# Latent attention: a pair of heads side by side with unsplit fp32 probabilities, in place of single heads with split ones

## The chip, the core and the metric

The kernel runs on one core of a Trainium2 chip. The metric is the time of one execution on the device, in microseconds (us), less is better. The engines are TensorE (PE, its weight loads PEld), VectorE (DVE), ScalarE (ACT), GpSimd (POOL) and SyncE (SP), whose queue issues most transfers.

## The reference, cut to what matters

Two transformer blocks in a row. The change is in the second one, in its latent attention: 16 heads, 1024 queries and 1280 keys (256 of a context, 1024 of the sequence). A head's queries and keys have 64 dimensions of their own and 32 rotated ones (the keys' rotated part is common to all heads), its values 64.

```python
q = (rms_norm_2(cq, q_norm_w) @ w_q_up).reshape(b, l, N_ATTN_HEADS, QK_NOPE_DIM + QK_ROPE_DIM)
kv = (rms_norm_2(ckv, kv_norm_w) @ w_kv_up).reshape(b, l, N_ATTN_HEADS, QK_NOPE_DIM + V_HEAD_DIM)
...
s = (jnp.einsum("bqhd,bkhd->bhqk", q_nope, k_nope)
     + jnp.einsum("bqhr,bkr->bhqk", q_rope, k_rope)) * ATTN_SCALE
p = jax.nn.softmax(s.astype(jnp.float32), axis=-1).astype(v.dtype)
return jnp.einsum("bhqk,bkhd->bqhd", p, v)
```

## The kernel before

All data is fp32. A product in full precision is made in one of two ways. A plain fp32 matmul shows as two records on PE. A split one turns each operand into a high part (type fp32r, made by a cast) and a low part (the rest, by a subtraction) and takes three fp32r matmuls, high by high, high by low and low by high, each one record.

The stage works through 32 units: for each of the 8 pairs of heads, first the even and then the odd head, each with two halves of 512 queries. A unit has 10 steps, one for each 128 keys. In a step PE computes the scores transposed (keys on partitions, 512 queries along the row) with three fp32r matmuls (L3348 to L3350); ACT takes the exponential (L3420) and casts the high part of the probabilities (L3424); POOL subtracts the low part (L3291); and three steps later PE multiplies probabilities by values, again with three matmuls (`pv`, L3361 to L3363). The values carry 64 columns of ones beside the head's 64, so the softmax's denominators come out of the same products.

The maximum of each query must be known before the scores. PE therefore computes "row scores" (queries on partitions) of the next unit in one pass with the high parts, 4 groups of 128 queries (`row_scores`, L3319, three matmuls of 512, 512 and 256 columns into PSUM banks 0 to 2); DVE reduces each group (`maxima`, L3448) before PE may write the next one. `turn` (L3331) transposes the four columns of maxima with matmuls against the identity, and DVE writes them negated as one more row of the queries (L3457, L3459), opposite a row of ones in the keys.

The projections of the next pair (`PairProjections`) are plain fp32 matmuls in 8 groups, put between the steps of the pair's last two units: three of keys (L1493; 256, 512, 512 columns), two of queries (L1497), three of values (L1502). ACT copies each from PSUM bank 3 into `Kt`, `Q` and the value tiles; the high and low parts of keys and queries are made once for each head or unit by ACT (L3398, L3408) and POOL (L3265, L3275). DVE divides at a unit's end: `normalise` takes the reciprocal of the denominators (L3467) and multiplies (L3468). All orders are written out by hand as loops over units and steps; each engine works its queue in order and waits on semaphores. SP only loads the weights of the next pairs (L1480).

Of the kernel before, what the change touches and what calls it, by code (L numbers as in the profile page):

```python
# [7 lines left out]
AX = mybir.AxisListType  # L8
# [4 lines left out]
P = 128  # L13
# [1441 lines left out]
class PairProjections:  # L1455
# [4 lines left out]

    def __init__(self, k, n, cqT, ckvT, krT, qr, Q, Kt, V, v_raw, wts):
        self.k, self.n = k, n
        self.cqT, self.ckvT, self.krT, self.qr, self.Q, self.Kt, self.V, self.wts = cqT, ckvT, krT, qr, Q, Kt, V, wts
        self.v_raw = v_raw
        self.sems = k.sems("pair_weights_in0", "pair_weights_in1", "pair_products", "pair_out", "rope_placed",
                           "rows_zeroed", "rows_set", "values_high", "values_low")
        self.w_in = self.sems[0:2]
        self.ready, self.out, self.placed, self.zeroed, self.rows_set, self.v_high, self.v_low = self.sems[2:]

    def uses(self, pv_done, q_high, q_low, k_high, k_low, pv_before):  # L1470

        self.pv_done, self.q_high, self.q_low, self.k_high, self.k_low = pv_done, q_high, q_low, k_high, k_low
        self.pv_before = pv_before
# [9 lines left out]
    def products(self, pe, p, g):  # L1483
# [4 lines left out]
        if p or g:  # L1488
            pe.wait_ge(self.out, 8 * p + g)
        if g < 3:  # L1490
            t0, tn = ALL_BLOCKS[g]
            for c in range(2):
                mm = pe.matmul(ps[:, 3, 0:tn], wk[:, c, :], ckvT[:, c, t0:t0 + tn], start=(c == 0), stop=(c == 1))  # L1493
        elif g < 5:
            b = g - 3
            for c in range(3):
                mm = pe.matmul(ps[:, 3, :], wq[:, c, :], cqT[:, c, b * HALF:(b + 1) * HALF],  # L1497
                               start=(c == 0), stop=(c == 2))
        else:
            for t in range(4 * (g - 5), min(4 * (g - 4), NT)):  # L1500
                for c in range(2):
                    mm = pe.matmul(ps[:, 3, (t % 4) * P:(t % 4 + 1) * P], ckvT[:, c, t * P:(t + 1) * P],  # L1502
                                   wv[:, c, :], start=(c == 0), stop=(c == 1))
        mm.then_inc(self.ready, 1)

    def evacuate(self, act, p, g):
        ps, Q, Kt, vh = self.k.ps, self.Q, self.Kt, self.V[p % 2][0]
        act.wait_ge(self.ready, 8 * p + g + 1)
        if g < 3:
            t0, tn = ALL_BLOCKS[g]  # L1510
            if g == 0 and p:
                act.wait_ge(self.k_high, 2 * p)
                act.wait_ge(self.k_low, 2 * p)
            act.copy(Kt[0][0:64, t0:t0 + tn], ps[0:64, 3, 0:tn])
            act.copy(Kt[1][64:128, t0:t0 + tn], ps[64:128, 3, 0:tn]).then_inc(self.out, 1)
        elif g < 5:
            cols = slice((g - 3) * HALF, (g - 2) * HALF)
            if g == 3 and p:
                act.wait_ge(self.q_high, 4 * p)
                act.wait_ge(self.q_low, 4 * p)  # L1520
            act.copy(Q[0][0:64, cols], ps[0:64, 3, :])
            act.copy(Q[1][64:128, cols], ps[64:128, 3, :]).then_inc(self.out, 1)
        else:
            t0 = 4 * (g - 5)
            n = min(4, NT - t0)
            if g == 5 and p >= 2:
                act.wait_ge(self.pv_done, self.pv_before(p - 1))
            src = ps[:, 3, 0:n * P].rearrange("p (t e) -> p t e", t=n)
            if p or g > 5:
                act.wait_ge(self.v_low, 3 * p + g - 5)  # L1530
            else:
                act.wait_ge(self.rows_set, 1)
            act.copy(self.v_raw[:, 0:n, :], src)
            act.copy(vh[:, t0:t0 + n, 0:HD], src[:, :, 0:HD])
            act.copy(vh[:, t0:t0 + n, 2 * HD:3 * HD], src[:, :, HD:2 * HD]).then_inc(self.out, 1)

    def values_low(self, pool, p, g):

        t0 = 4 * (g - 5)
        n = min(4, NT - t0)  # L1540
        vh, vl = self.V[p % 2]
        if p == 0 and g == 5:
            pool.wait_ge(self.rows_set, 1)
        pool.wait_ge(self.out, 8 * p + g + 1)
        for a, b in ((0, 0), (HD, 2 * HD)):
            ins = pool.tensor_tensor(vl[:, t0:t0 + n, b:b + HD], self.v_raw[:, 0:n, a:a + HD],
                                     vh[:, t0:t0 + n, b:b + HD].bitcast(F32), ALU.subtract)
        ins.then_inc(self.v_low, 1)
        pool.wait_ge(self.v_low, 3 * p + g - 4)

    def wait_bank(self, pe, u):

        p = u // 4
        issued = 8 * (p + 1) + (5 if u % 4 == 3 and p + 1 < self.n else 0)
        pe.wait_ge(self.out, issued)

    def wait_values(self, pe, p):
        if p == 0:
            pe.wait_ge(self.rows_set, 1)
        pe.wait_ge(self.out, 8 * (p + 1))  # L1560
        pe.wait_ge(self.v_low, 3 * (p + 1))

    def wait_keys(self, engine, p):
        if p == 0:
            engine.wait_ge(self.rows_set, 1)
        engine.wait_ge(self.out, 8 * p + 3)

    def wait_queries(self, engine, p):
        engine.wait_ge(self.placed, p + 1)
        engine.wait_ge(self.out, 8 * p + 5)  # L1570

    def place_rope(self, pool, p):
# [7 lines left out]
        pool.wait_ge(self.placed, p + 1)  # L1580

    def constant_rows(self, dve):

        Q, Kt, V, krT = self.Q, self.Kt, self.V, self.krT
        dve.memset(Q[1][32:64, :], 0.0)
        dve.tensor_copy(Kt[0][64:96, :], krT[0:RD, :])
        dve.tensor_copy(Kt[1][0:32, :], krT[0:RD, :])
        dve.memset(Kt[0][96:97, :], 1.0)
        v_raw = self.v_raw
        dve.memset(v_raw[:, 0, 0:HD], 1.0)  # L1590
        dve.memset(v_raw[:, 1, 0:HD], 0.0).then_inc(self.v_high, 1)
        dve.wait_ge(self.v_high, 1)
        for high, low in V:
            dve.tensor_copy(high[:, :, HD:2 * HD], v_raw[:, 0:1, 0:HD].to_broadcast([P, NT, HD]))
            dve.tensor_copy(low[:, :, HD:2 * HD], v_raw[:, 1:2, 0:HD].to_broadcast([P, NT, HD]))
        dve.memset(Kt[1][32:64, :], 0.0).then_inc(self.zeroed, 1)
        dve.wait_ge(self.zeroed, 1)
        dve.memset(Kt[1][32:33, :], 1.0).then_inc(self.rows_set, 1)

# [1618 lines left out]
def latent_attention(k, units, lay, scale, pairs):  # L3218
# [3 lines left out]
    NPT, NPR, LAG = 2, 4, 3  # L3222
    kh = [lay(f"k_high{i}", [P, T], F32R) for i in range(2)]
    kl = [lay(f"k_low{i}", [P, T], F32R) for i in range(2)]
    qh = [lay(f"q_high{i}", [P, HALF], F32R) for i in range(2)]
    ql = [lay(f"q_low{i}", [P, HALF], F32R) for i in range(2)]
    prh = [lay(f"probs_high{i}", [P, HALF], F32R) for i in range(NPR)]
    prl = [lay(f"probs_low{i}", [P, HALF], F32R) for i in range(NPR)]
    mx = [lay(f"mx{i}", [P, 4]) for i in range(2)]
    rec = lay("rec", [P, HALF])  # L3230
    pt = [pairs.krT[:, i * HALF:(i + 1) * HALF] for i in range(NPT)]
    (k_high, k_low, k_low_half, q_high, q_low, s_ready, maxed, turned, row_high, row_set, st_ready, exped, probs_high,
     probs_low, pv_done, chain, normed) = sems = k.sems(
        "k_high", "k_low", "k_low_half", "q_high", "q_low", "row_scores", "row_maxed", "max_turned", "max_row_high", "max_row_set",
        "scores", "exped", "probs_high", "probs_low", "pv", "dve_chain", "normed")
    U, KEYS = len(units), T // P
    NQ = HALF // P
    pairs.uses(pv_done, q_high, q_low, k_high, k_low, lambda p: KEYS * 4 * p)
    sems = sems + pairs.sems

    def groups_at(u, i):

        if u // 4 + 1 < pairs.n and u % 4 >= 2:
            at = {0: 0, 1: 1, 3: 2, 5: 3, 7: 4} if u % 4 == 2 else {1: 5, 3: 6, 5: 7}
            if i in at:
                return [(u // 4 + 1, at[i])]
        return []

    with nc.Block() as block:
        @block.sync  # L3250
        def _(sp):
            pairs.load(sp, 2, pairs.n)
            k.ws.load_until(sp, k.ws.taken)

        @block.gpsimd
        def _(pool):
            def keys_low(kid, piece):
                w = units[2 * kid]
                a, b = w["rows_max"]
                s = slice(piece * (T // 2), (piece + 1) * (T // 2))  # L3260
                if piece == 0:
                    pool.wait_ge(k_high, kid + 1)
                    if kid >= 2:
                        pool.wait_ge(st_ready, KEYS * 2 * (kid - 1))
# [682 lines left out]
```

## Time and profile before

| | us |
|---|---|
| median of 3 runs (4696.46 to 4703.23) | 4699.39 |
| profiled execution, first to last instruction | 4695.5 |
| PE busy, matmul records | 4111.1 |
| DVE busy | 2792.6 |
| ACT busy | 2189.2 |
| POOL busy | 1031.8 |

The profiled execution's own time is its span of 4695.5 us and the few us of launch around it that no engine's record shows; the median of the runs is 3.9 us above that span. The stage of the change is some 760 us of the span, from about 2357 to 3125 us. A stage before it (`query_rope`) and one after it (the next projection) are untouched. Durations of matmul records overlap: a record lasts until its results are written, while the next one has already begun, so the distance from start to start is what a matmul costs in a row of them.

### The profile page before, as it was taken

To read this page: it belongs to the slowest core of one execution; us is meant where nothing else is said; L and a number is where in the kernel's file an instruction comes from. 1 tells how busy PE (TensorE), PEld (TensorE's weight loads), DVE (VectorE), ACT (ScalarE), POOL (GpSimd) and SP (SyncE) were. 2 spreads that over 40 slices of the span, in tenths; PEclk is the share of its full clock that TensorE was granted. 3 is DMA by queue.
4 is the path that set the end of the run, shared out by engine and by line. 5 is a ranking of instruction groups with operands and counts; after the bars stand their busy time and mean duration, and the time that the engine had idled before them with its cause. 6 is when DMAs were issued, how large, how long until landed. Compare 5 with 4: busy or idle time off the path is not lost. (4 is left out here: it accounts for less than half of the span.)

```text
span 4695.5 us, 58650 instructions
## 1 busy us (share of the span) xinstructions
PE 4111.1 (88%) x21924; PEld 3153.4 (67%) x21924; DVE 2792.6 (59%) x4053; ACT 2189.2 (47%) x3990; POOL 1031.8 (22%) x1172
## 2 busy tenths in 40 slices
PE   7989788988989987987879999969979897999898
PEld 5765577876765666665647666657756676888686
DVE  4745557966655557866544544544876564565555
ACT  4532245445532346444446666644544353444344
POOL 0001002620001000610047777740037000110100
PEclk8989899988999999997989999989989898999999
DMA  4100012655100011023000000022000543111243
GB/s 166 37 14 1 30 49 93 220 194 170 37 19 0 12 58 63 2 91 101 27 5 9 5 5 5 1 82 59 27 6 1 201 149 90 40 51 54 73 147 139
DMA packets 182477, 296.98 MB, mean 63 GB/s; under 512 B 45290, under 2 KB 111082, under 8 KB 182196
## 3 DMA queue, kind: packets, MB, share of 16 engines
q1 hardware_dynamic: 181636, 293.02, 18.3%
q8 instruction: 177, 2.90, 0.2%
q14 instruction: 104, 0.85, 0.1%
q0 software_dynamic: 416, 0.05, 0.0%
q10 hardware_dynamic: 144, 0.15, 0.0%
HBM read 262.17 MB, written 31.03 MB: 62 GB/s over the span
## 5 line engine op out<-in xcount | busy, mean ns | idle before, releaser
L500 DVE TENSOR_TENSOR x_low<-buf_a,x_high 128x1280 fp32r<-128x1280 f32 (+4 forms) x384 | 376.4, 980 | 434.2 <-ACT x_high L469 431.0
L469 ACT CAST x_high<-buf_a 128x1280 fp32r<-128x1280 f32 (+4 forms) x384 | 327.7, 853 | 572.5 <-PE ps L528 492.1
L526 PE MATMUL ps<-x_high,w_high 128*128 128x512 f32 (+1 forms) x1344 | 499.1, 371 | 103.3 <-DVE w_low L504 98.4
L527 PE MATMUL ps<-x_low,w_high 128*128 128x512 f32 (+1 forms) x1344 | 487.0, 362 | 0.0
L528 PE MATMUL ps<-x_high,w_low 128*128 128x512 f32 (+1 forms) x1344 | 486.6, 362 | 0.0
L3291 POOL TENSOR_TENSOR probs_low<-kr_t,probs_high 128x512 fp32r<-128x512 f32 x320 | 411.6, 1286 | 179.9 <-ACT probs_high L3424 119.3
L2993 PE MATMUL ps<-w_high,x_high 128*128 128x512 f32 x896 | 365.2, 408 | 95.9 <-DVE w_low L2836 92.1
L3448 DVE TENSOR_REDUCE mx<-ps 128x1 f32<-128x1280 f32 x128 | 190.9, 1492 | 323.3 <-PE ps L3319 322.7
L526 PEld LDWEIGHTS ps<-x_high,w_high 128*128 128x128 f32 x1344 | 261.4, 195 | 175.0 <-DVE x_low L500 116.4
L2994 PE MATMUL ps<-w_low,x_high 128*128 128x512 f32 x896 | 359.0, 401 | 0.0
L2995 PE MATMUL ps<-w_high,x_low 128*128 128x512 f32 x896 | 358.7, 400 | 0.0
L2836 DVE TENSOR_TENSOR w_low<-w,w_high 128x1024 fp32r<-128x1024 f32 x170 | 208.0, 1224 | 197.1 <-ACT w_high L2949 197.0
L2949 ACT CAST w_high<-w 128x1024 fp32r<-128x1024 f32 x170 | 178.4, 1049 | 262.9 <-PE ps L2995 255.9
L2102 PE MATMUL ps<-x_high,w_high 128*128 128x512 f32 x704 | 278.1, 395 | 12.7 <-DVE w_low L2198 12.7
L528 PEld LDWEIGHTS ps<-x_high,w_low 128*128 128x128 f32 x1344 | 261.1, 194 | 38.8
L527 PEld LDWEIGHTS ps<-x_low,w_high 128*128 128x128 f32 x1344 | 261.8, 195 | 33.0
L526 PE MATMUL ps<-w_high,x_high 128*128 128x512 f32 (+2 forms) x608 | 220.4, 363 | 72.4 <-DVE w_low L504 68.8
L2104 PE MATMUL ps<-x_high,w_low 128*128 128x512 f32 x704 | 279.6, 397 | 0.0
L2103 PE MATMUL ps<-x_low,w_high 128*128 128x512 f32 x704 | 278.7, 396 | 0.0
L2993 PEld LDWEIGHTS ps<-w_high,x_high 128*128 128x128 f32 x896 | 173.8, 194 | 146.8 <-issue 110.9
L2194 DVE TENSOR_TENSOR x_low<-attn_t,x_high 128x512 fp32r<-128x512 f32 x176 | 145.4, 827 | 202.8 <-ACT x_high L2147 192.8
L3420 ACT ACTIVATE kr_t<-ps 128x512 f32<-128x512 f32 x320 | 191.6, 599 | 133.7 <-PE ps L3350 71.6
(433 smaller groups left out, 9487.7 us busy)
## 6 DMA issues: line engine op xcount, KB each, us to landing
w<-in_w_out SPq DMA_DIRECT2D x26, 2048.0 KB, 8.9
w<-in_w_mod SPq DMA_DIRECT2D x24, 2048.0 KB, 9.2
w<-in_w_down SPq DMA_DIRECT2D x15, 2048.0 KB, 7.9
w<-in_w_in SPq DMA_DIRECT2D x26, 1024.0 KB, 5.1
w<-in_w_up SPq DMA_DIRECT2D x22, 1024.0 KB, 7.6
w<-in_w_in SPq DMA_DIRECT2D x7, 2048.0 KB, 8.8
x<-in_x SPq DMA_DIRECT2D x16, 512.0 KB, 9.2
scratch_branches<-buf_b SPq DMA_DIRECT2D x4, 1280.0 KB, 6.0
```

What stands on the lines that cost most here:

```text
L469: act.copy(xh[i % NX][:, 0:s["tn"]], x_of(s)).then_inc(x_high, 1)
L500: dve.tensor_tensor(xl[i % NX][:, 0:s["tn"]], x_of(s), xh[i % NX][:, 0:s["tn"]].bitcast(F32), ALU.subtract).then_inc(x_low, 1)
L526: pe.matmul(g["out"], lhs[0][:, :], rhs[0][:, :], start=(s["kk"] == 0), stop=False)
L527: pe.matmul(g["out"], lhs[0][:, :], rhs[1][:, :], start=False, stop=False)
L528: mm = pe.matmul(g["out"], lhs[1][:, :], rhs[0][:, :], start=False, stop=s["last"])
L2102: pe.matmul(o, wh[w % NW][:, c], xh[x % NX][:, :], start=(kk == 0), stop=False)
L2103: pe.matmul(o, wh[w % NW][:, c], xl[x % NX][:, :], start=False, stop=False)
L2104: mm = pe.matmul(o, wl[w % NW][:, c], xh[x % NX][:, :], start=False, stop=(kk == KD - 1))
L2993: pe.matmul(o, a[:, t], wh[i % NW][:, c], start=(s["kk"] == 0), stop=False)
L2994: pe.matmul(o, a[:, t], wl[i % NW][:, c], start=False, stop=False)
L2995: mm = pe.matmul(o, b[:, t], wh[i % NW][:, c], start=False, stop=s["last"])
L3291: pool.tensor_tensor(prl[g % NPR][:, :], pt[g % NPT], prh[g % NPR][:, :].bitcast(F32), ALU.subtract).then_inc(probs_low, 1)
```

## The change

The stage works on 16 blocks instead of 32 units: a pair of heads with one half of the queries. Numbering the blocks `u` from 0, an even block is a pair's first half of the queries, an odd one its second. A block has 10 steps of 128 keys; a step has the scores of both heads (s = 0 and 1), still split.

- `pv`: the probabilities stay fp32, unsplit, and so do the values, without columns of ones. For each step there are four plain fp32 matmuls of 256 columns, each 64 output rows high: the first head writes PSUM partitions 0 to 63, the second 64 to 127, in turn. They run for two steps at once, after every even step.
- Denominators: POOL adds the probabilities of steps 0 to 7 up (`acc`), DVE those of steps 8 and 9 (`late`), and four fp32 matmuls with a tile of ones sum over the 128 partitions (`sums`), in step 2 of the next block. `normalise` runs once for a block, on 128 partitions, in step 3 of the next block.
- Maxima: `turn` and the two DVE instructions behind it go. DVE's reduction writes the negated maximum as fp32r, and SP copies each column of 128 maxima straight into the query's row, 8 transfers of 128 four-byte elements for a block. The row's low part goes.
- Row scores of the next block: 8 groups, in steps 1, 2, 3 (two), 4, 5 and 6 (two).
- Projections: groups of the next pair in an even block's steps 1, 2, 3 (keys), 5, 7 (queries) and an odd block's steps 3, 5, 7 (values). ACT writes the keys' high part straight from PSUM and DVE the low part (`keys_low`). `Kt` and the low parts of the values go. The queries' low parts move from POOL to DVE.
- PSUM: scores, projection groups and `sums` share a ring of three banks; each waits until what stood in its bank three jobs before has been read. Six probability tiles take the place of two with four split ones.

```diff
+    def keys_low(self, dve, p, g, bank):
+
+        ps, (t0, tn) = self.k.ps, ALL_BLOCKS[g]
+        dve.wait_ge(self.k_high, 3 * p + g + 1)
+        for odd in range(2):
+            rows, cols = slice(64 * odd, 64 * odd + 64), slice(t0, t0 + tn)
+            ins = dve.tensor_tensor(self.kl[p % 2][odd][rows, cols], ps[rows, bank, 0:tn],
+                                    self.kh[p % 2][odd][rows, cols].bitcast(F32), ALU.subtract)
+        ins.then_inc(self.k_low, 1)
...
+    NPT, NSB, PART = 6, 3, 2 * P
...
+    pt = [pairs.krT[:, i * HALF:(i + 1) * HALF] for i in range(2)]
+    acc = [[lay(f"acc{i}{s}", [P, HALF]) for s in range(2)] for i in range(2)]
+    late = [lay(f"late{s}", [P, HALF]) for s in range(2)]
+    rec = late[0]
...
+    U, KEYS, NQ = 2 * pairs.n, T // P, HALF // P
+    EARLY = KEYS - 2
+    ADDS = 2 * EARLY
+    STEPS = [(u, i) for u in range(U) for i in range(KEYS)]
+    ENDS = [0, 1, 2, 4, 5, 6, 8, 8, 8, 8]
+
+    def tile_no(u, i, s):
+        return 2 * (KEYS * u + i) + s
+
+    def rows_at(u, i):
+        return list(range(ENDS[i - 1] if i else 0, ENDS[i])) if u + 1 < U else []
...
     def groups_at(u, i):
 
-        if u // 4 + 1 < pairs.n and u % 4 >= 2:
-            at = {0: 0, 1: 1, 3: 2, 5: 3, 7: 4} if u % 4 == 2 else {1: 5, 3: 6, 5: 7}
-            if i in at:
-                return [(u // 4 + 1, at[i])]
-        return []
+        p = u // 2 + 1
+        at = {1: 0, 2: 1, 3: 2, 5: 3, 7: 4} if u % 2 == 0 else {3: 5, 5: 6, 7: 7}
+        return [(p, at[i])] if p < pairs.n and i in at else []
...
+    ring, jobs = {}, []
+    for g in range(8):
+        ring["group", 0, g] = len(jobs)
+        jobs.append(("group", 0, g))
+    for n, (u, i) in enumerate(STEPS):
+        for s in range(2):
+            ring[u, i, s] = len(jobs)
+            jobs.append((u, i, s))
+        for p, g in groups_at(u, i):
+            ring["group", p, g] = len(jobs)
+            jobs.append(("group", p, g))
+        if i == 2 and u:
+            ring["sum", u - 1] = len(jobs)
+            jobs.append(("sum", u - 1))
+    ring["sum", U - 1] = len(jobs)
+    jobs.append(("sum", U - 1))
+
+    def bank(*job):
+        return 3 + ring[job] % NSB
+
+    def wait_ring(pe, *job):
+        n = ring[job] - NSB
+        if n < 0:
+            return
+        if jobs[n][0] == "group":
+            pairs.wait_out(pe, *jobs[n][1:])
+        elif jobs[n][0] == "sum":
+            pe.wait_ge(inverted, jobs[n][1] + 1)
+        else:
+            pe.wait_ge(exped, tile_no(*jobs[n]) + 1)
...
         @block.sync
         def _(sp):
-            pairs.load(sp, 2, pairs.n)
-            k.ws.load_until(sp, k.ws.taken)
+            for u in range(U):
+                if u % 2 == 0 and u // 2 + 1 < pairs.n and u:
+                    pairs.load(sp, u // 2 + 1, u // 2 + 2)
+                for s in range(2):
+                    sp.wait_ge(maxed, 2 * NQ * u + NQ * (s + 1))
+                    sp.wait_ge(q_low, 2 * u + s + 1)
+                    for j in range(NQ):
+                        sp.dma_start(qh[u % 2][s][ROW[s]:ROW[s] + 1, j * P:(j + 1) * P].bitcast(F32),
+                                     mx[u % 2][:, NQ * s + j:NQ * s + j + 1].bitcast(F32)).then_inc(row_set[u % 2][s], 16)
+                if u == 0:
+                    k.ws.load_until(sp, k.ws.taken)
 
...
+            for u in range(U):
                 if u >= 2:
-                    pool.wait_ge(st_ready, KEYS * (u - 1))
-                pool.tensor_tensor(ql[u % 2][a:b, :], w["q"][a:b, :], qh[u % 2][a:b, :].bitcast(F32),
-                                   ALU.subtract).then_inc(q_low, 1)
-                pool.wait_ge(q_low, u + 1)
-
-            for g in range(5, 8):
-                pairs.values_low(pool, 0, g)
-            pairs.place_rope(pool, 0)
-            keys_low(0, 0)
-            keys_low(0, 1)
-            queries_low(0)
+                    pool.wait_ge(summed, u - 1)
+                for i in range(1, EARLY):
+                    for s in range(2):
+                        a, m = acc[u % 2][s][:, :], tile_no(u, i, s)
+                        pool.wait_ge(exped, m + 1)
+                        if i > 1:
+                            pool.wait_ge(added, n - 1)
+                        pool.tensor_tensor(a, a if i > 1 else pt[tile_no(u, 0, s) % NPT], pt[m % NPT], ALU.add).then_inc(added, 1)
+                        n += 1
+                    if i == 4 and u % 2 == 0 and u // 2 + 1 < pairs.n:
+                        pool.wait_ge(added, n)
+                        pairs.place_rope(pool, u // 2 + 1)
+                        pool.wait_ge(pairs.placed, u // 2 + 2)
+                for s in range(2):
+                    pool.wait_ge(late_done, 2 * u + s + 1)
+                    pool.wait_ge(added, n - 1)
+                    pool.tensor_tensor(acc[u % 2][s][:, :], acc[u % 2][s][:, :], late[s][:, :], ALU.add).then_inc(added, 1)
+                    n += 1
+
...
+            def pv(u, i):
+                pe.wait_ge(exped, tile_no(u, i, 1) + 1)
+                if i == 0:
+                    pe.wait_ge(pairs.v_out, 3 * (u // 2) + 3)
+                    if u >= 2:
+                        pe.wait_ge(normed, u - 1)
+                for c in range(0, HALF, PART):
+                    for s in range(2):
+                        mm = pe.matmul(ps[s * HD:(s + 1) * HD, 6 + u % 2, c:c + PART], pairs.V[u // 2 % 2][:, i, s * HD:(s + 1) * HD],
+                                       pt[tile_no(u, i, s) % NPT][:, c:c + PART], start=(i == 0 and c == 0),
+                                       stop=(i == KEYS - 1), skip_group_check=True)
+                mm.then_inc(pv_done, 1)
+
+            def sums(u):
+                pe.wait_ge(added, ADDS * (u + 1))
+                wait_ring(pe, "sum", u)
+                for c in range(0, HALF, PART):
+                    for s in range(2):
+                        mm = pe.matmul(ps[s * HD:(s + 1) * HD, bank("sum", u), c:c + PART], ones[:, :],
+                                       acc[u % 2][s][:, c:c + PART], start=(c == 0), stop=True, skip_group_check=True)
+                mm.then_inc(summed, 1)
...
+            for n, (u, i) in enumerate(STEPS):
+                for s in range(2):
+                    scores(u, i, s)
+                for p, g in groups_at(u, i):
+                    group(p, g)
+                for r in rows_at(u, i):
+                    row_scores(u + 1, r)
+                if n % 2 == 0 and n >= 2:
+                    for b in (n - 2, n - 1):
+                        pv(*STEPS[b])
+                    if i == 2 and u:
+                        sums(u - 1)
+            for b in (len(STEPS) - 2, len(STEPS) - 1):
+                pv(*STEPS[b])
+            sums(U - 1)
...
-            def turn(u):
-
-                r = units[u]["row"]
-                pe.wait_ge(maxed, NQ * (u + 1))
-                if u >= 1:
-                    pe.wait_ge(row_set, u)
-                pairs.wait_bank(pe, u)
-                for i in range(NQ):
-                    mm = pe.matmul(ps[r:r + 1, 3, i * P:(i + 1) * P], mx[u % 2][:, i:i + 1], k.ident[:, :],
-                                   start=True, stop=True)
-                mm.then_inc(turned, 1)
...
-                vh, vl = units[u]["v"](i)
-                o = ps[:, 6 + u % 2, :]
-                pe.matmul(o, vh, prh[g % NPR][:, :], start=(i == 0), stop=False)
-                pe.matmul(o, vl, prh[g % NPR][:, :], start=False, stop=False)
-                pe.matmul(o, vh, prl[g % NPR][:, :], start=False, stop=(i == KEYS - 1)).then_inc(pv_done, 1)
...
-                dve.wait_ge(turned, u + 1)
-                if u >= 2:
-                    dve.wait_ge(st_ready, KEYS * (u - 1))
-                dve.wait_ge(q_low, u + 1)
-                dve.tensor_scalar(qh[u % 2][r:r + 1, :], ps[r:r + 1, 3, :], -1.0, None, ALU.mult).then_inc(row_high, 1)
-                dve.wait_ge(row_high, u + 1)
-                dve.scalar_tensor_tensor(ql[u % 2][r:r + 1, :], ps[r:r + 1, 3, :], -1.0,
-                                         qh[u % 2][r:r + 1, :].bitcast(F32), ALU.mult, ALU.subtract).then_inc(row_set, 1)
+                dve.tensor_reduce(mx[u % 2][:, r:r + 1], src, AX.X, ALU.max, negate=True).then_inc(maxed, 1)
...
+            def add_late(u):
+                for s in range(2):
+                    a, b = (tile_no(u, EARLY + j, s) for j in range(2))
+                    dve.wait_ge(exped, b + 1)
+                    if u >= 1:
+                        dve.wait_ge(added, ADDS * u)
+                    dve.tensor_tensor(late[s][:, :], pt[a % NPT], pt[b % NPT], ALU.add).then_inc(late_done, 1)
 
             def normalise(u):
-                w = units[u]
-                a, b = (64, 0) if w["odd"] else (0, 64)
-                bank = 6 + u % 2
+                dve.wait_ge(summed, u + 1)
                 dve.wait_ge(pv_done, KEYS * (u + 1))
-                link(dve.reciprocal(rec[a:a + 64, :], ps[b:b + 64, bank, :]))
-                dve.tensor_tensor(w["out"], ps[a:a + 64, bank, :], rec[a:a + 64, :], ALU.mult).then_inc(normed, 1)
+                dve.reciprocal(rec[:, :], ps[:, bank("sum", u), :]).then_inc(inverted, 1)
+                dve.wait_ge(inverted, u + 1)
+                dve.tensor_tensor(out(u), ps[:, 6 + u % 2, :], rec[:, :], ALU.mult).then_inc(normed, 1)
                 dve.wait_ge(normed, u + 1)
 
-            for u in range(U):
-                for i in range(NQ):
-                    maxima(u, i)
-                    if i == 1 and u >= 2:
-                        normalise(u - 2)
```

Two places on PE, of a pair in the middle. Before (L3348 to L3350 are scores, L3361 to L3363 probabilities by values, L3319 row scores, L1493 a keys' projection), in the third unit of a pair:

```order
L3319 MATMUL ps<-k_high_383_23234,q_high_387_23238 128x512 x2
L3319 MATMUL ps<-k_high_383_23234,q_high_387_23238 128x256
L1493 MATMUL ps<-ckv_t_21805,wk_372_23041 128x512 x2
L3348 MATMUL ps<-q_high_386_23237,k_high_383_23234 128x512
L3349 MATMUL ps<-q_low_388_23239,k_high_383_23234 128x512
L3350 MATMUL ps<-q_high_386_23237,k_low_385_23236 128x512
L3361 MATMUL ps<-probs_high_391_23242,v_high_363_23032 128x512
L3362 MATMUL ps<-probs_high_391_23242,v_low_364_23033 128x512
L3363 MATMUL ps<-probs_low_395_23246,v_high_363_23032 128x512
```

Now, at the end of an odd block's step 2 and in step 3 (L3345 is `pv`, L3355 `sums`, L3329 to L3331 scores, L1507 a values' projection, L3316 row scores):

```order
L3345 MATMUL ps<-pt_398_23251,v_361_23030 64x256
L3345 MATMUL ps<-pt_399_23252,v_361_23030 64x256
L3355 MATMUL ps<-acc_400_23253,ones_23248 64x256
L3355 MATMUL ps<-acc_401_23254,ones_23248 64x256
...
L3331 MATMUL ps<-q_high_388_23241,k_low_382_23235 128x512
L1507 MATMUL ps<-wv_368_23037,ckv_t_21805 128x128 x8
L3316 MATMUL ps<-k_high_379_23232,q_high_385_23238 128x512 x2
L3316 MATMUL ps<-k_high_379_23232,q_high_385_23238 128x256
L3316 MATMUL ps<-k_high_379_23232,q_high_385_23238 128x512 x2
L3316 MATMUL ps<-k_high_379_23232,q_high_385_23238 128x256
```

The projection of step 3 now stands three jobs of the PSUM ring behind `sums`, and two groups of row scores follow it with nothing between them.

On DVE, an even block's steps 1 to 3 and what follows (L3444 is `maxima`, L3449 the queries' low part, L1541 `keys_low`, L3463 and L3465 `normalise`):

```order
L3444 TENSOR_REDUCE mx_394_23247<-ps 128x1
L3449 TENSOR_TENSOR q_low_392_23245<-q_360_23029,q_high_388_23241 128x512
L3463 RECIPROCAL late_404_23257<-ps 128x512
L3465 TENSOR_TENSOR attn_t_21803<-ps,late_404_23257 128x512
L1541 TENSOR_TENSOR k_low_381_23234<-ps,k_high_377_23230 64x512
L1541 TENSOR_TENSOR k_low_382_23235<-ps,k_high_378_23231 64x512
L3444 TENSOR_REDUCE mx_394_23247<-ps 128x1 x6
```

Before, DVE's queue held only maxima, the two row instructions and `normalise`; the last keys' low parts and six of the eight maxima now stand behind the reciprocal.

## Rows read from the trace of the kernel before

**Rows 1.** Busy times of a stretch: stretch, us, PE, PEld, DVE, ACT, POOL, clock, DMA, GB/s
```profile
2587.00:2679.00 92.00, 87.60 (x387) 63.25 (x387) 45.59 (x33) 60.34 (x106) 69.19 (x58) 1.00 0.02 6
```
**Rows 2.** Timeline of SP's queue: start, duration, instruction; the weights of two pairs
```profile
2761.12 0.37 SPq L1480 DMA_DIRECT2D wq<-in_wq_nope  x1
...
2852.57 0.37 SPq L1480 DMA_DIRECT2D wq<-in_wq_nope  x1
```
**Rows 3.** Groups by form, 2365 to 3125 us: count, busy, mean ns, idle before
```profile
L3291 POOL TENSOR_TENSOR probs_low<-kr_t,probs_high 128x512 fp32r<-128x512 f32 x320 | 411.6, 1286 | 179.9 <-ACT probs_high L3424 119.3 <-issue 29.9 <-POOL probs_low L3291 9.0
...
L3448 DVE TENSOR_REDUCE mx<-ps 128x1 f32<-128x1280 f32 x128 | 190.9, 1492 | 323.3 <-PE ps L3319 322.7
...
L3467 DVE RECIPROCAL rec<-ps 64x512 f32<-64x512 f32 x32 | 107.4, 3355 | 14.6 <-PE ps L3363 13.7
...
L3468 DVE TENSOR_TENSOR attn_t<-ps,rec 64x512 f32<-64x512 f32 x32 | 22.0, 689 | 1.1
```
**Rows 4.** Timeline of PE and DVE at 2702 us
```profile
2702.52 0.40 PE L3363 MATMUL ps<-probs_low,v_high 128*128 128x512 f32 x1
...
2702.76 0.74 PE L3319 MATMUL ps<-k_high,q_high 128*128 128x512 f32 x3
...
2703.33 0.40 PE L3348 MATMUL ps<-q_high,k_high 97*128 97x512 f32 x1
...
2703.53 1.49 DVE L3448 TENSOR_REDUCE mx<-ps 128x1 f32<-128x1280 f32 x1 [5.30 <-PE ps L3319]
```
**Rows 5.** Timeline of plain fp32 projections and the copy behind one
```profile
2373.11 2.84 PE L1497 MATMUL ps<-cq_t,wq 128*128 128x512 f32 x6 [1.26 <-ACT q L1522]
...
2375.99 0.58 ACT L1521 COPY q<-ps 64x512 f32<-64x512 f32 x1 [2.93 <-PE ps L1497]
...
2377.22 2.05 PE L1502 MATMUL ps<-wv,ckv_t 128*128 128x128 f32 x16 [1.26 <-ACT q L1522]
```
**Rows 6.** PE timelines of the recurrence, windows narrowing on one burst; L1052 writes 64 rows
```profile
805.54 0.28 PE L1070 MATMUL ps<-x 64*128 64x128 f32 x2
805.75 0.45 PE L1052 MATMUL ps<-v,ket 128*64 128x64 f32 x8
...
805.97 0.23 PE L1052 MATMUL ps<-v,ket 128*64 128x64 f32 x2
806.13 0.59 PE L1094 MATMUL ps<-masks,ident 128*128 128x384 f32 x1
```
**Rows 7.** Three waits of PE and the stretches after them (columns as rows 1)
```profile
3190.83 0.58 PE L526 MATMUL ps<-w_high,x_high 128*128 128x512 f32 x1 [3.54 <-DVE w_low L504]
...
3191.00:3194.50 3.50, 3.50 (x9) 2.75 (x9) 0.89 (x2) 0.00 (x0) 0.00 (x0) 0.51 0.02 5
3194.50:3200.00 5.50, 5.50 (x30) 4.61 (x30) 2.59 (x5) 2.09 (x4) 0.00 (x0) 1.00 0.00 0
...
3298.24 0.36 PE L526 MATMUL ps<-x_high,w_high 128*128 128x256 f32 x1 [2.07 <-DVE w_low L504]
...
3298.30:3303.00 4.70, 4.70 (x25) 3.89 (x26) 4.59 (x6) 0.98 (x1) 0.00 (x0) 1.00 0.00 0
...
3330.62 0.35 PE L526 MATMUL ps<-x_high,w_high 128*128 128x256 f32 x1 [2.01 <-DVE w_low L504]
...
3330.60:3334.40 3.80, 3.78 (x13) 3.25 (x14) 3.73 (x5) 0.95 (x2) 0.00 (x0) 0.55 0.00 0
```
**Rows 8.** PE timeline: the stage's first matmul, its first scores, its last scores
```profile
2356.99 1.10 PE L1493 MATMUL ps<-ckv_t,wk 128*128 128x256 f32 x4 [3.48 <-PEq L73]
...
2405.57 0.77 PE L3348 MATMUL ps<-q_high,k_high 97*128 97x512 f32 x1 [1.61 <-DVE q_low L3459]
...
3116.54 0.39 PE L3350 MATMUL ps<-q_high,k_low 128*128 128x512 f32 x1
```
**Rows 9.** Transfer issues: count, KB each, median us to landing; two made of 1024 four-byte elements
```profile
cond<-in_c SPq DMA_DIRECT2D x2, 4.0 KB, 2.7
...
gain_col<-in_mix_pre_norm POOLq DMA_DIRECT2D x1, 4.0 KB, 8.2
```

More of the change, by code:

```diff
@@ L1537, in values_low @@
[L1537 to L1549, printed above, removed]
@@ L3215, in halves, with latent_attention @@
         return [r[:, :, :, i, :] for i in range(2)]
-def latent_attention(k, units, lay, scale, pairs):
+def latent_attention(k, out, lay, scale, pairs):
     nc, ps = k.nc, k.ps
[L3222 to L3239, printed above, removed]
-    def groups_at(u, i):
-        if u // 4 + 1 < pairs.n and u % 4 >= 2:
-            at = {0: 0, 1: 1, 3: 2, 5: 3, 7: 4} if u % 4 == 2 else {1: 5, 3: 6, 5: 7}
-            if i in at:
-                return [(u // 4 + 1, at[i])]
-        return []
@@ new lines, in _, with queries_high @@
+        @block.scalar
+        def _(act):
+            def queries_high(u, s):
+                a, b = ROWS[s]
+                if u >= 2:
+                    act.wait_ge(st_ready, tile_no(u - 2, KEYS - 1, 1) + 1)
+                    act.wait_ge(q_low, 2 * (u - 2) + s + 1)
+                act.wait_ge(pairs.placed, u // 2 + 1)
+                act.wait_ge(pairs.q_out, u + 1)
+                act.copy(qh[u % 2][s][a:b, :], pairs.Q[s][a:b, u % 2 * HALF:(u % 2 + 1) * HALF]).then_inc(q_high, 1)
+            for g in range(4):
+                pairs.evacuate(act, 0, g, bank("group", 0, g))
+            act.wait_ge(rows_set, 2)
+            queries_high(0, 0)
+            queries_high(0, 1)
+            for g in range(4, 8):
+                pairs.evacuate(act, 0, g, bank("group", 0, g))
@@ L3469, in normalise @@
                 dve.wait_ge(normed, u + 1)
-            for u in range(U):
-                for i in range(NQ):
-                    maxima(u, i)
-                    if i == 1 and u >= 2:
-                        normalise(u - 2)
-                row(u)
-            for u in range(U - 2, U):
-                normalise(u)
-    k.done(sems)
+            constant_rows()
+            for g in range(3):
+                pairs.keys_low(dve, 0, g, bank("group", 0, g))
+            for r in range(2 * NQ):
+                maxima(0, r)
+                if r < 2:
+                    queries_low(0, r)
@@ new lines, in _ @@
+            for u, i in STEPS:
+                if i == 0 and u:
+                    add_late(u - 1)
+                if i == 3 and u:
+                    normalise(u - 1)
+                for p, g in groups_at(u, i):
+                    if g < 3:
+                        pairs.keys_low(dve, p, g, bank("group", p, g))
+                for r in rows_at(u, i):
+                    maxima(u + 1, r)
+                if u + 1 < U and i in (1, 2):
+                    queries_low(u + 1, i - 1)
+            add_late(U - 1)
```

374 lines of the change are left out of this document (147 added, 227 removed).

## The prediction

> **What bounds the stage now.** I read the busy times by stretch first. In the 92 us of [rows 1], one pair of heads, PE is busy 87.6, POOL 69.2, ACT 60.3, DVE 45.6, at full clock: the stage is PE's. The weight loads of two pairs lie 91.5 us apart [rows 2], which is what a pair costs. The starts on PE show what fills it: an fp32r matmul of 512 columns takes 0.23 us (2702.52 to 2702.76), a group of row scores 0.57 (to 2703.33), and DVE's reduction starts 0.77 after the group's first matmul and lasts 1.49 [rows 3, 4]. So two row groups with nothing between them are 2.4 us apart: 0.89 to the reduction after a wait, 1.49, 0.05 back to PE. A plain fp32 matmul has two records; six of 512 columns last 2.84, 0.43 from start to start, 2.56 in all; sixteen of 128 columns take 1.8 without the last one's tail [rows 5]. A pair's projections are then 14.0 us.
>
> **Work on PE.** Scores and row scores stay: for a pair 120 x 0.23 = 27.6 and 16 x 0.57 = 9.1. Probabilities by values were 120 x 0.23 = 27.6. Now they are ten bursts of 8 matmuls of 256 columns, 16 records of 0.213 (half of 0.427 [rows 5]). Whether two heads overlap decides: one after the other a burst is 3.41 us. The before kernel has such a pattern: L1052 writes partitions 0 to 63 and 64 to 127 in turn, 64 columns each, which alone would take 8 x 0.053 = 0.43 us. Its eight records start at 805.75, the last two at 805.97, and the next instruction at 806.13 [rows 6]. The first six records thus pass in 0.22 us where 0.32 would be needed in a row, and most of the rest is the change of form: the burst begins 0.21 after the last L1070 (usual distance 0.11), loses 0.05 at its first pair and 0.09 at its exit. So they run two at a time. I take 8 x 0.22 + 0.24 = 2.0 us for a burst, bounds 2.0 and 3.65. Ten are 20.0, `sums` twice 0.9. `turn`, 4 x 1.0, goes. PE's work for a pair: 27.6 + 9.1 + 14.0 + 20.0 + 1.8 = 72.5 us, against 82 in the same count before.
>
> **Waits that the new order makes**, followed from the start of a block's step 2. In an odd block `sums` ends at 5.3 and its result is there at 5.5. DVE's reciprocal (3.35, [rows 3]) ends at 8.85, and PE, after scores, is at 6.75 with a projection that needs the bank: it waits 2.15. Then two row groups meet, where DVE first ends `normalise`: 1.75. In step 6 two meet again: 1.8. Small ones: 0.8. In an even block DVE is later: `keys_low` of the second key group waits for two ACT copies of 0.58 [rows 5], takes 2 x 0.69 (priced by the nearest PSUM operation of 64 rows [rows 3]), and two small operations follow; the reciprocal runs from 8.5 to 11.85 and PE waits 3.55. The third key group ends at 13.6; ACT's copies, `keys_low` and the maximum of row group 2 follow one another until 17.9, and PE waits 3.8 from 14.2. Step 6 costs 1.75, small ones 0.7. Together 16.3, and 0.1 after each of eight waits: 17.1. A pair: 89.6 us, 1.9 less than now. Most of the gain in work is given back to waits on DVE.
>
> **The clock.** After a wait of 3.54 us the granted clock was 0.51 for 3.5 us and then 1.00; after 2.07 it stayed at 1.00; after 2.01 it fell to 0.55 [rows 7]. The levels are 1.2 and 2.4 GHz. The stage now runs at 1.00 [rows 1]. A fall of 3.4 us costs up to 1.7 us of dense work. For an even block I count two falls, 2.8 us (the second key group and the scores behind row group 3 run slower), for an odd one 1.2 (a chance of two in three). With 0.7 for small slips a pair is 94.3 us, 2.8 more than now.
>
> **What costs nothing.** POOL adds 16 x 1.29 us for a block (price of L3291 [rows 3]) and 2.1 for the rotated part, 23 of 41 to 48 us; six tiles of probabilities let it lag three steps. ACT loses its casts. DVE has 20 us of work for a block; it is its order that costs. If POOL's cover were gone, each us beyond a block's time would count 16 times. The row transfers: the last maximum of an odd block is there at 28.0, the second head's scores need the row at 36.0; four issues of 0.37 to 0.5 us [rows 2] take 1.8, so 6.2 us are left for a landing. 1024 four-byte elements landed in 2.7 us from SP's queue, in 8.2 from POOL's [rows 9]; I take the first, since it is the same queue, and keep both. The next pair's weights now stand in SP's queue behind a block's rows, but a block early. Nothing queues behind those.
>
> **Prologue and end.** Now the first scores come 48.6 us after the first matmul [rows 8]. After: constants on DVE and `keys_low` hold the first query product to +11; product, copy and casts to +17; eight row groups with projections between the first four to +41; the row at +45.5, 4.5 after the last maximum (bounds 40 and 52). That is 3.6 less (first scores count from 0.7 before). Scores to last scores took 3116.8 - 2405.5 = 711.3. After: seven pairs of 94.3 = 660.1, less 6.0 in the first block (no `sums` yet) and 0.9 (the last pair fetches none), 4.2 for its steps 0 and 1, and 60.2 for the last pair without projections (35.5 + 22.2 + 2.5 for the clock) = 717.6, 6.3 more. The tail is 0.6 longer (8.7 for 8.1). Sum: +6.3 - 3.6 + 0.6 = +3.3 on the span of 4695.5. The median is 3.9 above the span; the same offset gives 4702.7, and I write **4702**.
>
> **Rivals.**
> 1. *The clock holds and the slips stay away.* Then 7 x 4.7 and 2.5 go, less 1.5 in the first block: -34, 4669. For it: a wait of 2.07 us did nothing [rows 7]. Against: 3.54 did. Faster from 13 us of the 34 on. Chance 0.18.
> 2. *The heads overlap less or not at all* in bursts of 256 columns. Place: `pv`, 80 bursts; price 1.65 each = 132, and 14 for `sums`, 4848. One tenth of that already makes the kernel slower. For it: L1052 is 64 columns wide, and no row shows 256. Against: a wider burst has less edge. Chance 0.09. For three such column tiles of 512 columns the Trainium skill ("TensorE: Matmul & The Clock Gate", on packing small matmuls, measured speedup) gives 2.38 times. By an estimate from that page, 1.59 for two, a burst would be 2.39 and the time 4735; by rows 6 nothing is lost beyond the edges, and the trace is nearer to the full factor.
> 3. *The rows come late.* With 8.2 us to landing every odd block waits 2.0 and every even one 0.3: +18, 4720. Against it is the 2.7 of the same queue. Chance 0.06.
> 4. *The added probabilities bound the stage* (the change doesn't do what it says, and POOL sets the pace): with less than half of POOL's time free this needs additions of 2.5 us, twice the row's. With other slips of either sign: 0.07.
>
> **Numbers.** About 0.2%, 9.4 us, is what a measurement of this kernel can tell from none. My forecast (chance 0.60) has its own range of 4680 to 4727 from the prologue (12 us wide) and the clock (0 to 2 us each way for each fall): 0.14 faster, 0.25 same, 0.21 slower. Rival 1 adds 0.18 faster, rivals 2 and 3 0.15 slower, rival 4 0.03 and 0.04. Faster 0.35, same 0.25, slower 0.40. The range, 4655 to 4755, takes in rivals 1 and 3 and a partial rival 2 and leaves out 0.15.
>
> **What would show it.** The weight loads of the pairs 92 to 96 us apart; bursts of 16 records in 1.9 to 2.1 us; PE's waits of 3.4 to 3.8 us twice in an even block, released by the reciprocal (L3463) and a maximum (L3444), and of 2 us in an odd one; a granted clock of 0.85 to 0.95 in the stage; no wait on a transfer after the first block; POOL under 60% busy. I am wrong if a burst is over 2.1 us, if the clock stays at 1.00, or if DVE's copies and reductions come in another time than the chain above.

## The result, and the profile after

The changed kernel takes 4730.81 us (median of 4 runs, 4729.51 to 4736.45), the kernel before 4700.51 in the same comparison: a ratio of 1.0071, 95% interval 1.0057 to 1.0084. It is slower by 0.7%; forecast were 4702 and "slower" with a chance of 0.40.

The two waits of an even block that carry most of the forecast, in the PE timeline of the kernel after (start, duration, what it is; in brackets the idle time before it and what ended it). L1498 is the third key group behind `sums`, the second L3316 is row group 3:

```profile
2903.40 1.98 PE L1498 MATMUL ps<-ckv_t,wk 128*128 128x512 f32 x4 [3.26 <-DVE late L3463]
2904.82 1.13 PE L3316 MATMUL ps<-k_high,q_high 96*128 96x512 f32 x3
2909.75 1.40 PE L3316 MATMUL ps<-k_high,q_high 96*128 96x512 f32 x3 [3.80 <-DVE mx L3444]
```

The same time in DVE's timeline. The reciprocal holds the first wait. Then come the key group's low parts, the maximum of row group 2, and only then can PE write row group 3:

```profile
2900.00 3.35 DVE L3463 RECIPROCAL late<-ps 128x512 f32<-128x512 f32 x1
2903.38 0.69 DVE L3465 TENSOR_TENSOR attn_t<-ps,late 128x512 f32<-128x512 f32 x1
2906.69 1.39 DVE L1541 TENSOR_TENSOR k_low<-ps,k_high 64x512 fp32r<-64x512 f32 x2 [2.62 <-ACT k_high L1519]
2908.11 1.49 DVE L3444 TENSOR_REDUCE mx<-ps 128x1 fp32r<-128x1280 f32 x1
```

What PE waited for between 2410 and 3110 us (us, times, longest). In the same stretch of before the largest such group is 18.5 us, with no wait over 1.2. The wait of 3.8 us is one of 3.3 in every second pair:

```profile
PE ps L3316 <- DVE mx L3444: 72.1, 56, 3.8
PE ps L1498 <- DVE late L3463: 19.7, 6, 3.3
PE ps L1507 <- DVE late L3463: 13.7, 7, 2.0
```

Busy times by stretch, columns as in [rows 1]: two pairs, and 6.8 us behind the wait of 3.80:

```profile
2591.75:2690.86 99.11, 84.62 (x409) 55.79 (x408) 42.98 (x34) 32.61 (x58) 43.52 (x34) 0.90 0.03 6
2690.86:2786.31 95.45, 80.15 (x410) 53.22 (x408) 42.98 (x34) 32.62 (x58) 43.51 (x34) 0.95 0.03 6
2908.40:2915.20 6.80, 5.45 (x15) 3.98 (x17) 3.08 (x3) 1.20 (x2) 2.04 (x2) 0.50 0.03 0
```

PE is busy 80 to 85 us of 95 to 99, and at a granted clock of 0.90 to 0.95: part of that busy time is matmuls at 1.2 GHz. In [rows 1] it was 87.6 of 92 at 1.00. POOL went from 69 to 44 us of a pair and ACT from 60 to 33; in the stretch of the waits above PE waits for neither. From scores to scores the six pairs in the middle take 95.4 or 99.1 in turn, 97.3 in the mean (96.8 between their `sums`, the figure used in the expectations). Before it was 91.5 [rows 2].

A burst, with the scores around it:

```profile
2933.70 0.40 PE L3331 MATMUL ps<-q_high,k_low 128*128 128x512 f32 x1
2934.03 1.95 PE L3345 MATMUL ps<-pt,v 128*64 128x256 f32 x16
2935.91 0.50 PE L3329 MATMUL ps<-q_high,k_high 97*128 97x512 f32 x1
2936.25 0.39 PE L3330 MATMUL ps<-q_low,k_high 96*128 96x512 f32 x1
```

It takes 1.88 us to the next start. The scores ahead of it take 0.33 to the burst and the first one behind it 0.34 to the next, each 0.1 more than the 0.23 inside a row of scores.

### The profile page after: what moved, and what is told of

Read it like the earlier page. It is cut to its first block and busy times, and to the rows that moved or that the text cites. A ratio compares the mean times of both kernels' runs of the same rounds, so it can differ in the third digit from the quotient of the medians.

```text
span 4730.0 us, 58204 instructions
## 1 busy us (share of the span) xinstructions
PE 4068.6 (86%) x22116; PEld 3084.2 (65%) x22116; DVE 2772.9 (59%) x4069; ACT 1966.6 (42%) x3606; POOL 836.5 (18%) x1000
## 5 line engine op out<-in xcount | busy, mean ns | idle before, releaser
L3444 DVE TENSOR_REDUCE mx<-ps 128x1 fp32r<-128x1280 f32 x128 | 190.9, 1492 | 218.6 <-PE ps L3316 217.9
L2100 ACT CAST x_high<-attn_t 128x512 fp32r<-128x512 f32 x176 | 109.1, 620 | 300.5 <-PE ps L2057 298.8
L3411 ACT ACTIVATE pt<-ps 128x512 f32<-128x512 f32 x212 | 126.1, 597 | 249.8 <-PE ps L3331 237.9
```

## The experiments

In the diffs, `-` is the changed kernel and `+` the experiment. The kernel before ran again beside each of the three batches of experiments, with medians of 4698.5, 4696.2 and 4694.5 us where it had 4700.5 beside the changed kernel. So a difference between two batches is good to some 6 us.

**Do the heads overlap?** The order of the matmuls in a burst:

```diff
-                for c in range(0, HALF, PART):
-                    for s in range(2):
+                for s in range(2):
+                    for u, i in steps:
+                        for c in range(0, HALF, PART):
```

> The four matmuls of the first head and then the four of the second in each burst, instead of heads in turn; nothing else changes. If neighbouring matmuls of two heads overlap (my theory), a burst of 16 records goes from 1.88 us to about 3.16 (7 slots of 0.427 instead of 4) and 80 bursts add about 100 us: 4830. Rival: 1.88 us comes from the 64 output rows alone and not from overlap; then the bursts stay at 1.9 and the time at 4731.

Measured: 4792 (one run), 61 above the changed kernel. A burst takes 2.79 at full clock, 0.91 more, and 80 bursts are 73 us. PE gets some of it back: it comes to the third key group later, so the waits on the reciprocal fall by 6 us (the longest from 3.3 to 2.4), and it is busy at half clock for some 5 us less. So the overlap is real, but the price is below the 1.28 expected. The PE timeline of one burst shows why (L3347 is `pv`):

```profile
2583.14 1.08 PE L3347 MATMUL ps<-pt,v 128*64 128x256 f32 x4
2584.06 0.38 PE L3347 MATMUL ps<-kr_t,v 128*64 128x256 f32 x1
2584.06 0.43 PE L3347 MATMUL ps<-pt,v 128*64 128x256 f32 x1
2584.27 0.38 PE L3347 MATMUL ps<-kr_t,v 128*64 128x256 f32 x1
2584.33 0.38 PE L3347 MATMUL ps<-pt,v 128*64 128x256 f32 x1
...
2584.98 1.03 PE L3347 MATMUL ps<-kr_t,v 128*64 128x256 f32 x4
```

In the program all eight records of the first head (tiles `pt`, then `kr_t`) stand ahead of the second head's (`pt`, then `kr_t`). Yet the second head's first `pt` begins together with the first head's first `kr_t`. The burst has 12 slots, not 14.

**Is it the clock?** Matmuls whose result nobody reads fill PE's waits. The edit fills six waits of a pair, since the one of 1.7 us in step 6 is in both blocks (the text below counts it once):

```diff
+            def fill(u, i, n):
+                wait_ring(pe, u, i + 1, 0)
+                a, b = ROWS[0]
+                for _ in range(n):
+                    pe.matmul(ps[:, bank(u, i + 1, 0), 0:256], kh[u // 2 % 2][0][a:b, 0:P], qh[u % 2][0][a:b, 0:256], start=True, stop=True)
...
+                    if i == 3 and u:
+                        fill(u, i, 23 if u % 2 == 0 else 13)
                     group(p, g)
                 for r in rows_at(u, i):
+                    if r == 3:
+                        fill(u, i, 27 if u % 2 == 0 else 11)
+                    if r == 7:
+                        fill(u, i, 11)
                     row_scores(u + 1, r)
```

> Matmuls of 256 columns whose results nobody reads stand in PE's five long waits of a pair (3.3, 3.8, 1.7, 2.0, 1.7 us), each batch a little shorter than the wait. The waits end when they did. Theory: the falls of the granted clock follow these waits, 99 us at half clock in the stage, 50 us lost. Then the stage stays at 1.00, matmul time at half clock goes below 15 us, and the time falls by 35 to 50 us to 4680 to 4695. Rival: the clock falls for the denser fp32 matmuls themselves, or filling costs as much as it gives; then the clock in the stage stays at 0.90 to 0.93 and the time at 4725 to 4745.

Measured: 4691.1 (ratio 0.9985, 0.9976 to 0.9995), 40 us below the changed kernel, with more work on PE and the same DVE. The busy times of one pair, and PE's waits:

```profile
2642.28:2734.37 92.09, 88.50 (x507) 62.17 (x505) 43.00 (x35) 32.62 (x57) 43.62 (x35) 1.00 0.03 6
```
```profile
PE ps L3316 <- DVE mx L3456: 23.2, 67, 0.6
PE ps L1498 <- DVE late L3475: 1.6, 6, 0.3
PE ps L1507 <- DVE late L3475: 1.0, 6, 0.2
```

A little of each wait is left, so the filling delayed nothing. A pair at full clock is 92.1 us, and the clock is worth 97.3 - 92.1 = 5.2 a pair.

**Which waits lower the clock?** The same edit in two halves.

> Of the filled waits only the two long ones of an even block (3.3 and 3.8 us) keep their unread matmuls; the short ones (1.7 to 2.0 us) are empty again. Theory of the prediction: the falls follow the long waits for sure and the short ones less often, so this alone gives over half of what all filled waits gave (40 us): 4700 to 4712. Rival: it is the sum of idle time that counts, and the short waits that follow one another in an odd block cause as many falls: 4712 to 4722.

> The other half: the waits of 1.7 to 2.0 us are filled, the two of 3.3 and 3.8 us are empty. Theory: less than half of the 40 us, since the falls behind the long waits stay: 4711 to 4722, with some 45 to 60 us at half clock left in the stage. Rival: as many falls hang on the short waits: 4700 to 4711.

Measured: 4712.8 (1.0035, 1.0022 to 1.0049) with the long waits filled, 4713.4 (1.0037, 1.0023 to 1.0052) with the short ones: 18 and 17 us of 40. The first lies at the edge between its two ranges and the second in the theory's, but neither half gives over half: both count alike, where the theory gave the long ones more. The two long waits of a pair add up to 7.1 us and the four short ones to 7.1 as well. That fits the rival's reading by the sum of idle time; two runs do not show it. With the long waits filled the longest wait on DVE in the stage was 2.0 us, and the clock still fell behind some of them: one of 1.99 ends at 2557.26, and from 2557.3 to 2560.5 the granted clock is 0.50.

```profile
PE ps L3316 <- DVE mx L3454: 50.3, 61, 1.7
PE ps L1507 <- DVE late L3473: 13.8, 7, 2.0
```

**Moving the division away.** The ring's job, `sums` and `normalise` go to step 8:

```diff
-        if i == 2 and u:
+        if i == 8 and u:
             ring["sum", u - 1] = len(jobs)
...
+                if i == 8 and u:
+                    sums(u - 1)
                 if n % 2 == 0 and n >= 2:
                     for b in (n - 2, n - 1):
                         pv(*STEPS[b])
-                    if i == 2 and u:
-                        sums(u - 1)
...
-                if i == 3 and u:
+                if i == 8 and u:
                     normalise(u - 1)
```

> The sums over partitions and the division of a block move from steps 2 and 3 of the next block to its step 8, ahead of the burst. Theory: the projection's waits of 3.3 us (even block) and 2.0 us (odd block) on the reciprocal go, and some of the falls behind them; the wait of 3.8 us for the fourth row group stays, since it hangs on the keys' low parts. A pair 96.8 becomes 88 to 90, the time 4670 to 4685. Rival: PE meets the same lateness of DVE one wait later (the wait of 3.8 grows by what the first one lost), and the time stays within 10 us of 4731.

Measured: 4688.3 (0.9984, 0.9974 to 0.9993). The waits on the reciprocal went from 33 us to 3, those on maxima stayed:

```profile
PE ps L3316 <- DVE mx L3444: 71.4, 54, 3.7
PE ps L3329 <- DVE late L3463: 3.0, 14, 0.2
```

The theory holds for the waits, but a pair is 92.2 and not 88 to 90, and the time is 3 us above the range. The pair lost its two waits (97.3 - 5.3 = 92.0) and gained nothing from the clock: falls now followed the waits that stayed.

**DVE's order alone.** The maxima of row groups 2 and 3 ahead of the third key group's low part:

```diff
                 for p, g in groups_at(u, i):
-                    if g < 3:
+                    if g < 2:
                         pairs.keys_low(dve, p, g, bank("group", p, g))
                 for r in rows_at(u, i):
                     maxima(u + 1, r)
+                for p, g in groups_at(u, i):
+                    if g == 2:
+                        pairs.keys_low(dve, p, g, bank("group", p, g))
```

> DVE reduces the third and fourth row groups before it makes the keys' low part of the third key group; PE's order is the same. Theory: the wait of 3.8 us in an even block becomes the 1.7 of two row groups that meet, so 2.1 us less in each of seven even blocks and half of the falls behind it: 4700 to 4716. Rival: the reciprocal ahead of it holds the queue and the wait stays above 3.3 us: 4725 to 4735.

Measured: 4722.2 (1.0038, 1.0021 to 1.0055), above what the theory said. The wait did what it should; row group 3 now waits 1.74 in place of 3.80:

```profile
2706.19 0.81 PE L3316 MATMUL ps<-k_high,q_high 96*128 96x512 f32 x3 [1.74 <-DVE mx L3444]
```

But the eight runs lie in two heaps: 4700.0, 4700.3 and 4707.0, in the theory's range, and five from 4722.0 to 4726.2. Two odd blocks of one execution, with the same waits and the same work, show how that can be; the clock column makes the difference of 4.2 us:

```profile
2552.85:2601.38 48.53, 42.84 (x223) 29.58 (x220) 20.61 (x17) 16.29 (x29) 21.27 (x17) 0.89 0.02 1
2649.40:2693.68 44.28, 38.30 (x223) 26.63 (x220) 20.61 (x17) 16.30 (x29) 21.25 (x17) 1.00 0.02 1
```

**Rows apart**, alone and with the division moved. Of the edit, the steps and PE's part (DVE follows with the low parts of the second and third key group behind a maximum):

```diff
-    ENDS = [0, 1, 2, 4, 5, 6, 8, 8, 8, 8]
+    ENDS = [0, 1, 3, 4, 5, 6, 7, 8, 8, 8]
...
+                ahead = i in (5, 7)
+                for r in rows_at(u, i):
+                    if ahead:
+                        row_scores(u + 1, r)
                 for p, g in groups_at(u, i):
                     group(p, g)
                 for r in rows_at(u, i):
-                    row_scores(u + 1, r)
+                    if not ahead and r != 2:
+                        row_scores(u + 1, r)
...
+                if i == 2 and u + 1 < U:
+                    row_scores(u + 1, 2)
```

> The eight row groups of a block are spread over steps 1 to 7, with a step, a projection or a burst between any two, and DVE reduces ahead of the keys' low parts of the second and third key group; sums and division stay in steps 2 and 3. Theory: the waits of PE on maxima (80 us in the stage: 3.8 and 1.7 in an even block, 1.7 and 1.7 in an odd one) fall below 15 us, the waits on the reciprocal stay (3.3 and 2.0): 65 us less idle, of which the clock may take or give 10, so 4660 to 4680. Rival: the reciprocal ahead of the maxima holds the row groups of steps 3 and 4, and more than 40 us of waits stay: 4700 or more.

> Both moves together: rows spread over steps 1 to 7, sums and division in step 8. Theory: a pair is the work of PE, 75.7 us at full clock, and small waits of 2 to 4 us, and the clock no longer falls: 78 to 81 us for 96.8, so 7.5 pairs give 120 to 140 us: 4590 to 4615. Rivals: the row of the second head comes late, since its last maximum is now taken in step 7, 6 to 7 us before it is needed, against 4 x 0.6 for the issues and 2.0 to landing: up to 2 us for each block, 4620 to 4645; or POOL and ACT, whose work is 25 us of a block that is now 39, hold the probability tiles: waits of scores on exponentials, over 4640.

Measured: alone 4672.7 (0.9949, 0.9935 to 0.9962), both 4578.0 (0.9746, 0.9733 to 0.9759). Alone, the time is in its range by another way than expected: PE's waits fell by 29 us and not by 65, and more came from the clock than the 10 allowed for (PE busy at half clock for 71 us of the stage, 103 in the changed kernel). The waits on maxima are 6.6 us, but those on the reciprocal grew from 3.3 and 2.0 to 5.2 us each, since one more maximum of 1.49 stands ahead of it and PE, with fewer waits behind it, is there sooner:

```profile
PE ps L1507 <- DVE late L3470: 36.0, 7, 5.2
PE ps L1498 <- DVE late L3470: 30.9, 6, 5.2
PE ps L3316 <- DVE mx L3451: 6.6, 22, 0.4
```

With both moves hardly a wait is left. The busy times of one pair and the waits:

```profile
2624.88:2701.44 76.56, 74.98 (x409) 50.73 (x408) 43.57 (x34) 32.51 (x58) 44.28 (x34) 1.00 0.04 7
```
```profile
PE ps L3316 <- DVE mx L3451: 9.8, 32, 0.9
PE ps L3329 <- DVE late L3470: 3.0, 14, 0.2
PE ps L3355 <- POOL acc L3297: 2.6, 1, 2.6
```

A pair is 76.6 us at a clock of 1.00, below the 78 to 81 expected, and the kernel is 12 us below the range expected. Against the changed kernel the two edits give 43 and 58 us alone and 153 together, for two reasons: each alone leaves waits that still lower the clock, and rows apart alone makes the waits on the reciprocal 34 us longer. Neither rival came: no wait on a row, none on exponentials.

**The rows' transfers.** On top of both moves, SP waits for each maximum and not for four:

```diff
-                    sp.wait_ge(maxed, 2 * NQ * u + NQ * (s + 1))
                     sp.wait_ge(q_low, 2 * u + s + 1)
                     for j in range(NQ):
+                        sp.wait_ge(maxed, 2 * NQ * u + NQ * s + j + 1)
```

> The kernel with both moves, and SP copies each column of maxima into the query's row as soon as it is there, not when all four of a head are. Theory: nothing waits for a row after the first block, so only the wait of the first block shortens, by the three issues of 0.6 that no longer stand behind the last maximum: 2 us less, which a measurement can't tell: within 0.2% of the kernel with both moves, 4578. Rival: rows are what sets the block in some way the waits hide, and each block gains up to 1 us: 4560 to 4567.

Measured: 4575.2 (0.9740, 0.9725 to 0.9754), the same as 4578.0 within the scatter. The rows are hidden.

## Why the prediction was right or wrong

**Direction and range** hold; 4731 is in 4655 to 4755, though above the forecast's own 4680 to 4727. The profiled spans differ by 34.5 us where the sum said 3.3. Of the signs, the bursts, the releasers, the clock (0.92 in the stage) and POOL came as written; the weight loads came 96.3 and 98.3 us apart in turn, outside the 92 to 96.

**The pair.** Predicted: 72.5 of work, 17.1 of waits, 4.7 for the clock and slips, 94.3. The runs take it apart: work is at most 75.0 (the busy time with both moves, where hardly a wait is left); a pair at full clock is 92.1, so the waits are at least 17.1 from start to start; the clock is 5.2. Sum 97.3. The waits came as followed: 3.3, 3.8 (or 3.3) and 1.7 in an even block for 3.55, 3.8 and 1.75, 2.0, 1.7 and 1.7 in an odd one for 2.15, 1.75 and 1.8, each with the releaser that was named.

**The step that failed** is the term "72.5", by up to 2.5 us a pair. A burst with its edges on both sides is 1.88 + 0.2 = 2.08 us for 2.00, 0.8 a pair; a score costs 0.233 for 0.23 and a row group 0.585 for 0.57, 0.6 together. The last 1.1 is mostly no work: a busy time counts a record's tail ahead of a wait, 0.16 us, and with both moves PE still waits six times in that pair, 1.0 us. With that taken off, the work is about 74.0, 1.5 over the count, and the waits about 18.1, 1.0 over theirs.

The rows of before showed the shortage already. The same count gives 82 us of work there. Its waits are 4.4 us idle [rows 1] and, by the timeline, 16 tails of 0.16, 7.0 in all. Together that is 89.0, and a pair took 91.5. The prediction set its count against this measured pair. From the measured pair with differences of counts it would have been 91.5 - 9.5 of work + 10.1 of waits + 4.7 = 96.8.

Six pairs make 19 us of the 31 that were missed, the first pair 2 and the last 4; there, by the timeline, the clock was at half speed for longer than counted. A further 2 lie behind the stage and 4 ahead of it, where the code is the same: the stage's first matmul came at 2361.0 in this profile and at 2356.9 in that of the kernel with both moves, so this part is no effect of the change.

**The clock** was right in kind and nearly in size (5.2 for 4.0, or 4.7 with the slips), but not in its reasons: I gave it to the long waits and a chance to the short ones, and the halves of the filled waits weigh the same. In the block shown above the third key group still ran at full clock behind its wait of 3.26, and the half clock came behind the wait of 3.80 alone, for 6.8 us. So the size came out nearly right in part by luck.

**Prologue**: 48.6 us to the first scores became 45.0, counted to the second head's scores as the prediction does; that is the 3.6 less that it said. The first head's scores came at 2400.81 already, the second head's waited 4.4 for its row. **Rows**: 128 transfers landed in 2.0 us (median), nearer to the 2.7 of SP's queue than to the 8.2 of POOL's; rival 3 is out. **Tail**: 0.6 longer from the last scores to the stage's last division, as predicted; the other 2.0 are those behind the stage.

**Rival 1**, the clock that holds, was built with filled waits: 4691, 40 us less, where its sum said 34. It did not come by itself. **Rival 2** is out: each record of a burst is one of two that start 7 ns apart, 0.216 from pair to pair, and heads in a row cost 61 us. The Trainium skill ("TensorE: Matmul & The Clock Gate", measured speedup) gives 2.38 for three column tiles of 32 outputs. Here two tiles of 64 take 1.88 us for what in a row would be 8 x 0.427 = 3.4, a factor of 1.8, or of 1.6 with the 0.2 us of edges. **Rival 4** is out: POOL is busy 44 us of 97.

So the expected gain is there: PE's busy time at full clock falls from 87.6 of 92 us [rows 1] to 75.0 for a pair. It was given back as waits on DVE (4.4 us idle before, about 15 after) and as time at half clock.

## What to carry to other kernels

When a change takes work off the bounding engine, follow the queue that it now waits for before counting the gain: here 12 us of work a pair went and PE's idle time rose by 11, all from one reciprocal, two low parts and row groups that met, none of it more work than DVE had time for. Waits that follow one another are one thing: mend them together, since one edit moved the lateness to the next wait, and the clock came back for good only when the longest regular wait was 0.9 us, or when all were filled. To price the clock by itself, fill the waits with matmuls that nobody reads, a little shorter than the wait.

## What the hardware showed that I had not expected

- Matmuls to different column halves start ahead of the program's order. With four matmuls of one head ahead of four of the other, the other head's began four records early and ran beside them (2584.06 above), so 2.79 us and not 3.16. The Trainium skill ("TensorE: Matmul & The Clock Gate", section "The mechanism") says that matmuls start and end strictly in the program's order; these records do not agree for two column tiles.
- Going from matmuls of 128 output rows to those of 64 and back costs 0.1 us on each side. It is the rows and not the plain fp32: with the sums in step 8, a key group of plain fp32 and 128 output rows starts 0.24 us after the last score ahead of it (2689.12 to 2689.36), against 0.33 for a burst.
- The clock's answer to waits of 1.7 to 3.3 us is not fixed: the same block ran in 44.3 and 48.5 us in one execution, and one kernel's runs lay in two heaps 20 us apart.
